# Weight rows of 8 KB at a memory pitch of 8,704 bytes instead of 8,192

**Profile.** How to read it: one execution, slowest core, us unless ns; L and a number is a source line. 1 busy time by engine, 2 the same in 40 slices (tenths; PEclk the granted TensorE clock), 3 DMA queues, 4 the chain that set the end, 5 groups by cost and what they waited for, 6 DMA issues and landing times.

```text
span 973.6 us, 12071 instructions; the slowest of 8 cores (969.1 to 973.6 us)
## 1 busy us (share of the span) xinstructions
PE 843.0 (87%) x4638; PEld 442.4 (45%) x4638; DVE 158.0 (16%) x217; ACT 199.2 (20%) x444; POOL 32.4 (3%) x21
## 2 busy tenths in 40 slices
PE   7999999999999999999999999977666675666666
PEld 6556566334565665235465467552112241241144
DVE  2242322103423232131112111101000000000000
ACT  2242633414325434412021011100000000000000
POOL 0000100300000100000040000000000000000000
PEclk9999999999999999999999999999999999999999
DMA  8999999999999999999999999999999999999996
GB/s 271 335 340 340 338 338 339 337 337 343 337 340 340 341 335 340 341 324 333 344 331 341 338 340 338 339 338 334 334 337 341 336 337 340 333 330 334 345 339 207
DMA packets 45283, 323.75 MB, mean 333 GB/s; under 512 B 5030, under 2 KB 5414, under 8 KB 6188
## 3 DMA queue, kind: packets, MB, share of 16 engines
q1 hardware_dynamic: 45228, 322.99, 98.3%
HBM read 322.71 MB, written 0.26 MB: 332 GB/s over the span
## 4 chain that ended last, share of the span: by engine, by line
DMA 52%; PE 46%; ACT 1%; SPq 0%; issue 0%; DVE 0%; ACTq 0%; DVEq 0%
DMA raw<-weights_dram 52%; PE acc_own L372 17%; PE acc_win L410 6%; PE acc_win L411 6%; PE acc_win L412 6%; PE acc_win L372 3%; PE acc_win L399 3%; PE side L423 1%; PE side L499 1%; PE side L473 1%; PE side L500 1%; PE side L501 1%; PE side L526 1%; PE acc_win L515 1%; ACT keys L818 0%
## 5 line engine op out<-in xcount | busy, mean ns | idle before, releaser
L372 PE MATMUL acc_own<-raw,own_h 128*64 128x512 f32 x896 | 207.0, 599 | 2.3 <-ACT u L784 1.5
L1008 DVE TENSOR_TENSOR w_lo<-raw,w_hi 128x1024 fp32r<-128x1024 f32 x64 | 78.1, 1225 | 209.9 <-ACT w_hi L744 203.6
L372 PEld LDWEIGHTS acc_own<-raw,own_h 128*64 128x64 f32 x896 | 59.4, 136 | 115.2 <-issue 113.7
L744 ACT ACTIVATE w_hi<-raw 128x1024 fp32r<-128x1024 f32 x64 | 67.2, 1055 | 180.3 <-PE acc_win L412 143.1
L410 PE MATMUL acc_win<-w_hi,hT_hi 128*128 128x512 f32 x256 | 103.4, 404 | 0.0
L411 PE MATMUL acc_win<-w_hi,hT_lo 128*128 128x512 f32 x256 | 100.0, 391 | 0.0
L412 PE MATMUL acc_win<-w_lo,hT_hi 128*128 128x512 f32 x256 | 99.8, 390 | 0.0
L372 PE MATMUL acc_win<-raw,kT 128*64 128x512 f32 x256 | 61.8, 601 | 36.2 <-DMA raw<-weights_dram 35.7
L372 PE MATMUL acc_own<-raw,kT 128*64 128x512 f32 x256 | 63.6, 615 | 33.9 <-DMA raw<-weights_dram 33.9
L384 PE MATMUL acc_win<-raw,kT 128*64 128x256 f32 x512 | 62.8, 384 | 32.6 <-DMA raw<-weights_dram 32.6
L372 PE MATMUL acc_win<-raw,own_h 128*64 128x512 f32 x256 | 60.1, 611 | 6.3 <-DMA raw<-weights_dram 4.4
(11 more groups left out here) (144 smaller groups left out, 569.1 us busy)
## 6 DMA issues: line engine op xcount, KB each, us to landing
raw<-weights_dram SPq DMA_DIRECT2D x303, 1024.0 KB, 15.5
x<-xw_dram SPq DMA_DIRECT2D x2, 1024.0 KB, 9.2
wide<-rel_near_dram SPq DMA_DIRECT2D x1, 768.0 KB, 17.3
u<-x_own_dram SPq DMA_DIRECT2D x1, 512.0 KB, 16.6
raw<-weights_dram SPq DMA_DIRECT2D x1, 512.0 KB, 12.5
raw<-weights_dram SPq DMA_DIRECT2D x2, 256.0 KB, 12.5
consts<-consts_dram SPq DMA_DIRECT2D x1, 384.0 KB, 16.6
out_dram<-kT SPq DMA_DIRECT2D x2, 128.0 KB, 1.8
```

Of the source, the lines that this page charges most:

```text
L372: done = nc.tensor.matmul(acc[h * CHUNK:(h + 1) * CHUNK, c * N:(c + 1) * N], stationary, moving[:, (h * cols + c) * N:(h * cols + c + 1) * N],
L744: nc.scalar.activation(w_hi[:, n % SPLIT, :], raw[:, slot_of("keys", i, k // 2), (k % 2) * HALF:(k % 2 + 1) * HALF], ACT.Copy).then_inc(sp ...
L1008: nc.vector.tensor_tensor(w_lo[:, n % SPLIT, :], raw[:, slot_of("keys", i, k // 2), (k % 2) * HALF:(k % 2 + 1) * HALF], w_hi[:, n % SPLIT, ...
```

**Old kernel.**

- time, median of 3 runs: 973.47 us (972.94 to 1030.29)
- time of the profiled execution: 975.17 us
- its span, slowest core (core 3): 973.6 us; all cores 969.1 to 973.6
- mean granted TensorE clock, by core: 0.991 to 0.998
- TensorE matmul busy: 843.0 us (87%)
- VectorE, ScalarE busy: 158.0 us (16%), 199.2 us (20%)

**Reference program.**

```python
h = rms(x, norm1_g)
qa, ka, va, qb, kb, vb, bg, cg, xc = split(h @ w_in)      # w_in: 2048 x 18432
g_a, g_b, g_c = split(sigmoid(h @ w_gate + b_gate))       # w_gate: 2048 x 6144
out_a = chunked_relpos_attention(rms(qa), rms(ka), va, rel_bias)
out_b = rms(differential_attention(rms(qb), rms(kb), vb, lam)) * (1 - lambda_init)
out_c = bg * causal_conv3(cg * xc)
x = x + (g_a * out_a + g_b * out_b + g_c * out_c) @ w_o   # w_o: 2048 x 2048
x = x + square(relu(rms(x, norm2_g) @ w_mlp1)) @ w_mlp2   # 2048 x 8192, 8192 x 2048
```

**Change tried.** The host lays each row of the weights out with 128 more float32 values behind it, all zero, so that row starts are 8,704 bytes apart and a tile is spread over 1,088 KB. The kernel's transfers take columns 0 to 2047 of each row, as before: 128 rows of 8 KB into the same buffers, in the same order, under the same waits. The last tile's three part transfers change in the same way. The reordering of the last tile's columns on the host is cut to the columns that are read. No other instruction of the program differs.

```diff
 CHUNK, HD, P = 64, 128, 128
+PAD = 128
...
-                rows, slot, full = weights[n * P:(n + 1) * P, :], raw[:, n % RING, :], raw_full[n % RING]
+                rows, slot, full = weights[n * P:(n + 1) * P, 0:D], raw[:, n % RING, :], raw_full[n % RING]
...
-        weights.append(np.empty((len(order) * P, d), np.float32))
+        weights.append(np.zeros((len(order) * P, d + PAD), np.float32))
         for j, load in enumerate(order):
-            weights[part][j * P:(j + 1) * P] = weight_tile(load, w_in, w_gate, w_o, w_mlp1, w2_part)
-        last = weights[part][-P:, n * 2:]
+            weights[part][j * P:(j + 1) * P, :d] = weight_tile(load, w_in, w_gate, w_o, w_mlp1, w2_part)
+        last = weights[part][-P:, n * 2:d]
```

**After the run.** The edit hardly moved the run time (-0.18%).

The kernel takes 972.50 us (median of 10 runs, 971.74 to 973.24) after the change and 973.71 us before it (10 runs). The ratio is 0.9982, with a 95% interval from 0.9973 to 0.9990: faster by 1.2 us between the medians and by 1.8 us by the ratio, a tenth to a fifth of a per cent.

A forecast was written before the change was run, and what follows sets the result against it. The prediction took the stream of weights to bound the kernel. It summed 973 us plus 0 to 5, less 0 to 3 for a better spread, to 974 us, 8 times in 10 between 956 and 994.

The forecast's parts named there:

- That the weights bound the kernel, and that nothing but addresses moves: Whole kernel: DMA engines busy 98.3% of the span with the weight stream; the change removes no byte, packet or wait.
- A cost of 0 to 5 us for rows that start off an 8 KB boundary: Weight stream: 8 KB runs starting off an 8 KB boundary cost memory 0 to 0.5% more, at most 5 us.
- 0 to 3 us for a better spread: Weight stream: shifted row starts may spread the 16 engines' reads better, taking off 0 to 3 us.
- That only the part from 650 us on can gain freely: From 650 to 950 us transfers alone set the time; from 25 to 650 us a faster stream gives 11 us at most.
- The rival that memory fetches the gap: Weight stream: memory pays as if 8,704 bytes were fetched per row, 6.25% more, 1,034 us; chance 17%.
- The rival that equal offsets collide today and that padding frees 5%: Weight stream: engines reading rows at equal offsets collide; 5% more rate would give about 948 us; chance 11%.

**Why the prediction was right that little would change and wrong on the sign.**

**That the weights bound the kernel, and that nothing but addresses moves: right.** The packets (45,283), the bytes and the median time to landing (15.5 us) are the same before and after, and the DMA engines are busy 98.3% and 98.1% of the span.

**The main cause.** The time of a weight packet hardly depends on whether its 8 KB row starts 8,192, 8,704 or 16,384 bytes after the one before. The stream sets the end, so the time hardly depends on it either. The mean packet took 386.5 ns before and 385.4 ns after; with rows 16,384 bytes apart it took 386.0 ns, and the kernel had a ratio of 0.9997 to the one before. That the spacing of rows can matter to this very stream was shown by putting them 512 KiB apart: packets of 461.0 ns and a kernel of 1184.82 us, 22% slower.

**A cost of 0 to 5 us for rows that start off an 8 KB boundary, less 0 to 3 us for a better spread, 974 us in all: here it failed.** The first term, the cost, does not show, and no row or run stood behind it. Of the rows at a pitch of 8,704 bytes, 15 of 16 start off the 8 KB boundaries counted from the first, yet the median packet stays at 309 ns and the share of packets up to 320 ns rises from 68.1 to 69.4%. With the row pitch of 8,704 bytes alone, and tiles starting every 2 MiB, the kernel had a ratio of 0.9982 (0.9971 to 0.9993), as the whole change has (0.9982, and 0.9987 when repeated): if there is a cost, it is smaller than the gain. The second term, up to 3 us for a better spread, was of the right size. The 1.0 ns between the mean packets is 1.0 x 39,061 / 16 = 2.4 us of the stream at most; about half of it reaches the end. But no row stood behind its 3 us either, so that its size fits is luck, and that a better spread is what shortens the packets is not shown. What is left is a gain of 1.2 us between the medians (973.71 to 972.50 us), where the forecast of 974 us stood half a microsecond above the 973.47 us that were known of the kernel before.

**That only the part from 650 us on can gain freely: right.** TensorE was busy 75.00 of 75.00 us from 325 to 400 us on core 0 in both kernels. From 400 to 475 us the stream there ran into the full ring in both, and SyncE waited 62.0 us for a free buffer before and 68.3 us after. Over the eight cores the stream after the change had a lead of 0.4 us at 400 us, none at 475 and 0.1 us at 650. From 650 to 950 us the mean rate rose from 338.25 to 339.4 GB/s, 1.0 us in 300, which is most of the gain.

**The rival that memory fetches the gap, 1,034 us: refuted.** A gap of 8 KB, sixteen times as long, left the kernel at a ratio of 0.9997 (0.9989 to 1.0006).

**The rival that equal offsets collide today and that padding frees 5%, 948 us: not at this pitch.** Two thirds of the packets already took up to 320 ns before, with a median of 309. The others took longer, and padding took 1 of the 77 ns by which the mean exceeds that median. Rows 512 KiB apart may collide, which is argued and not shown: 1.6% of the packets took over 2 us, and those bring 61 of the 75 ns of the rise. At 8 KB such packets are almost absent, so padding had nothing of the kind to remove.

**What stays open.** What the remaining 76 ns of the mean packet go to was not isolated; no run here let one core stream alone. Why 8,704 bytes help by a thousandth is not shown. The row pitch is enough for it: with tiles 2 MiB apart the ratio was 0.9982 at a row pitch of 8,704 bytes and 0.9997 at 16,384. But contiguous rows with 64 KB behind each tile had 0.9993 and 0.9990, and 70.2 and 70.0% of their packets took up to 320 ns, against 68.1% before and 69.2 to 69.9% with rows 8,704 bytes apart, so the tile pitch may give a part. Two executions of the kernel after differ by 0.7 ns in their mean packet (385.4 and 384.7 ns), so the 1 ns between before and after is near what one trace of each can tell; the ratios are the firmer sign.

**What to carry to other kernels.**

Look at the durations of single packets, not only at their mean: a pile at the fastest time with a moderate tail, as here, left little for a new layout, while a few packets of many times the usual length came with a layout that was 22% slower. Tiles of contiguous 8 KB rows needed no padding, and a gap that is not read cost nothing that showed at the length of the row; side by side in a wide matrix with 512 KiB rows, the same tiles cost those 22%. A faster stream pays only where it is waited for: from 400 to 475 us this one found buffers that TensorE had not freed.

**What the runs showed of the hardware that was not expected.**

The duration of an 8 KB packet is not one number. Its median is 309 ns in every kernel here, the one that is 22% slower too, and the layouts differ in how many packets take longer and by how much.

TensorE's clock did not matter in the last third of the execution after. Core 2 was granted 0.90 of the full 2.4 GHz from 650 to 950 us (0.81 from 675 to 800) and core 0 0.98. Windows of that stretch, core 0 and then core 2 (stretch, length, busy us of the matmuls, the weight loads, VectorE, ScalarE and GpSimd with their counts, clock, DMA share, GB/s):

```profile
650.00:950.00 300.00, 199.82 (x1024) 78.50 (x1024) 3.95 (x7) 10.98 (x15) 0.66 (x1) 0.98 1.00 340
...
650.00:950.00 300.00, 215.50 (x1030) 81.41 (x1028) 3.95 (x7) 10.38 (x14) 0.65 (x1) 0.90 1.00 339
```

Core 2's TensorE was busy 215.5 instead of 199.8 us, and its span was 970.7 us against 971.7: the slower matmuls fit into the waits for the weights, which came at 339 GB/s instead of 340.
